# Softmax order, score order, gather order, first expert splits and attention loads in a two-layer diffusion step

### What does this kernel compute?

```python
def trunk_layer(x, cvec, ...):
    shift1, scale1, gate1, shift2, scale2, gate2 = adaln(cvec, w_ada, b_ada)
    h = rmsnorm(x, g_attn) * (1 + scale1) + shift1
    zf, zq, zk, zv, zp = split(h @ w_in)
    attn = dense_attention(...)            # prompt
    attn = neighbourhood_attention(...)    # sample: 4 rows of 64, cached context keys, relative bias
    gf, ga, gp = split(sigmoid(h @ w_gate + b_gate))
    x = x + gate1 * ((gf * fourier(zf) @ w_fourier + ga * attn @ w_attn + gp * pool(zp) @ w_pool) @ w_out)
    h2 = rmsnorm(x, g_ffn) * (1 + scale2) + shift2
    return x + gate2 * peer_ffn(h2, ...)

def peer_ffn(h, wq, keys, u, v):           # 8 heads, 128 x 128 experts, 16 picked per head
    s = scores of (h @ wq) against two sets of 128 keys per head
    sv, si = top_k(s, 16)
    top, pos = top_k(all sums of the two sets' best, 16);  eid = the expert numbers at pos
    act = gelu(u[eid] . h);  return sum(softmax(top) * act * v[eid])
```

### Which lines change?

Five orders are changed; the arithmetic is the same.

- The prompt's attention softmax and its first gate are done on VectorE ahead of `indexed(1)`, the expert indices of the sample's second block; ScalarE's `exps_top(1)` moves back accordingly.
- The prompt's first queries and scores, and the last two stages, are done one to two weight units sooner.
- GpSimd issues two u gathers, and then a v gather and a u gather in turn, in place of five u gathers first.
- In the last layer the first four expert units are split inside the prompt's routing: `whi` ahead of the wait for the top scores, `wlo` ahead of the row numbers.
- The four loads of the attention bias are strewn between weight pairs, and the mask is added to the bias at `U_WF`, eight units later than before.

```diff
-QUERY_P = {U_Q + KC + 2: ("qp", 0), U_Q + KC + 3: ("qp", 1), U_Q + KC + 5: ("sp", 0), U_Q + KC + 6: ("sp", 1)}
+QUERY_P = {U_Q + KC + 1: ("qp", 0), U_Q + KC + 2: ("qp", 1), U_Q + KC + 3: ("sp", 0), U_Q + KC + 4: ("sp", 1)}
...
-              U_Q, U_Q + 2, U_Q + 5, U_Q + 8, U_Q + 12, U_Q + 15]
+              U_Q, U_Q + 2, U_Q + 5, U_Q + 8, U_Q + 11, U_Q + 14]
...
-                pairs(U_IN + 12, U_GF, weights(a["w_in"], UW, 2))
+                pairs(U_IN + 12, U_IN + 14, weights(a["w_in"], UW, 2))
                 sp.dma_start(KCT, ...)
-                for b in range(2):
-                    for r2 in range(2):
-                        r = 2 * b + r2
-                        sp.dma_start(BIAS[64 * r2:64 * r2 + 64, b], toeplitz[...]).then_inc(att_landed, 16)
+                def bias_part(r):
+                    b, r2 = r // 2, r % 2
+                    sp.dma_start(BIAS[64 * r2:64 * r2 + 64, b], toeplitz[...]).then_inc(att_landed, 16)
+                bias_part(0)
+                pairs(U_IN + 14, U_GF, weights(a["w_in"], UW, 3))
+                bias_part(1)
                 sp.dma_start(VC.rearrange("p (h d) -> p h d", h=HEADS), ...)
                 sp.dma_start(GTB, ...)
...
-                pairs(U_GF, U_WF, weights(a["w_gate"], 0))
+                pairs(U_GF, U_GF + 2, weights(a["w_gate"], 0))
+                bias_part(2)
+                pairs(U_GF + 2, U_GF + 4, weights(a["w_gate"], 0, 1))
+                bias_part(3)
+                pairs(U_GF + 4, U_WF, weights(a["w_gate"], 0, 2))
...
                 pool.wait_ge(rowid_ready, l + 1)
-                for j in range(UBUF):
-                    gather_u(l, j)
+                gather_u(l, 0)
+                gather_u(l, 1)
                 pool.wait_ge(aux_done, AUX_USE["g", l, TS // 4 - 1] + 1)
                 for n in range(KEYS + AHEAD):
...
                     if n < KEYS:
                         gather_v(l, n)
+                    if n + 2 < UBUF:
+                        gather_u(l, n + 2)
                     if n >= AHEAD and n - AHEAD + UBUF < PICKS:
                         gather_u(l, n - AHEAD + UBUF)
...
                 exps_top(0)
-                exps_top(1)
                 exps_prompt(0)
                 sigmoid_prompt(0)
                 exps_prompt(1)
                 small_prompt("y", 0, four_done_p)
+                exps_top(1)
...
-                stage(U_Q + 12)
+                stage(U_Q + 11)
                 for j in range(2):
                     scores_prompt(j)
-                stage(U_Q + 15)
+                stage(U_Q + 14)
...
+                if last:
+                    for i in range(SLOTS):
+                        expert_hi_of(i)
                 act.wait_ge(topp_ready, l + 1)
                 act.activation(GATEA[:], GATEA[:], ACT.Exp).then_inc(expp_ready, 1)
-                for i in range(SLOTS):
-                    expert_hi_of(i)
+                if not last:
+                    for i in range(SLOTS):
+                        expert_hi_of(i)
...
-                    if u == U_GF:
+                    if u == U_WF:
                         bias_masked()
+                        dve.drain()
...
                 chosen(1)
-                indexed(1)
                 scores_softmax(0)
                 gate_prompt(0, "gf")
                 scores_softmax(1)
+                indexed(1)
                 gates(0)
...
                 dve.tensor_tensor(gatea, TOPP, TOPP[:, :, 0:1].to_broadcast([P, HEADS, TOPK]), ALU.subtract)
                 dve.drain().then_inc(topp_ready, 1)
+                if last:
+                    for i in range(SLOTS):
+                        expert_lo(i)
                 pick_places(PABPf, PLACE1P, PLACE2P, FAR_ROWP)
...
-                for i in range(SLOTS):
-                    expert_lo(i)
+                if not last:
+                    for i in range(SLOTS):
+                        expert_lo(i)
```

More of the change, by code:

```diff
@@ L621, in layer @@
                     sp.dma_start(t, a[src]).then_inc(sconst_landed, 16)
-                pairs(U_IN + 12, U_GF, weights(a["w_in"], UW, 2))
+                pairs(U_IN + 12, U_IN + 14, weights(a["w_in"], UW, 2))
                 sp.dma_start(KCT, a["cache_k"][bass.ds(l, 1)].rearrange("o p c n -> (o p) c n")).then_inc(att_landed, 16)
-                for b in range(2):
-                    for r2 in range(2):
-                        r = 2 * b + r2
-                        sp.dma_start(BIAS[64 * r2:64 * r2 + 64, b],
-                                     toeplitz[bass.ds(l, 1), :, :, (3 - r) * GRID:(7 - r) * GRID]
-                                     .rearrange("o q h n -> (o q) h n")).then_inc(att_landed, 16)
+                def bias_part(r):
+                    b, r2 = r // 2, r % 2
+                    sp.dma_start(BIAS[64 * r2:64 * r2 + 64, b],
+                                 toeplitz[bass.ds(l, 1), :, :, (3 - r) * GRID:(7 - r) * GRID]
+                                 .rearrange("o q h n -> (o q) h n")).then_inc(att_landed, 16)
+                bias_part(0)
+                pairs(U_IN + 14, U_GF, weights(a["w_in"], UW, 3))
+                bias_part(1)
                 sp.dma_start(VC.rearrange("p (h d) -> p h d", h=HEADS),
@@ L1162, in layer @@
                         modulation(l + 1, p)
-                act.wait_ge(topp_ready, l + 1)
-                act.activation(GATEA[:], GATEA[:], ACT.Exp).then_inc(expp_ready, 1)
                 def expert_hi_of(i):
@@ L1169, in expert_hi_of @@
                     act.activation(whi[:, i % SLOTS], raw[:, i % SLOTS], ACT.Copy).then_inc(expert_hi, 1)
-                for i in range(SLOTS):
-                    expert_hi_of(i)
+                if last:
+                    for i in range(SLOTS):
+                        expert_hi_of(i)
+                act.wait_ge(topp_ready, l + 1)
+                act.activation(GATEA[:], GATEA[:], ACT.Exp).then_inc(expp_ready, 1)
+                if not last:
+                    for i in range(SLOTS):
+                        expert_hi_of(i)
                 for n in range(KEYS):
@@ L2175, in layer, with expert_lo @@
                     stage(i)
+                def expert_lo(i):
+                    dve.wait_ge(expert_hi, l * EUNITS + i + 1)
+                    dve.tensor_tensor(wlo[:, i % SLOTS], raw[:, i % SLOTS], whi[:, i % SLOTS].bitcast(F32), ALU.subtract)\
+                       .then_inc(v_split if ORDER[i][0] == "v" else u_split, 1)
                 gatea = GATEA[:].rearrange("p (h k) -> p h k", h=HEADS)
```

### Where does the old version spend its time?

One profiled execution on the slowest core, in us unless ns is written; L12 is line 12 of the kernel. 1 busy time (PEld: TensorE's weight loads), 2 busy tenths in 40 slices (PEclk: granted clock), 3 DMA queues, 4 the chain that ended last, 5 costly groups with the idle time before them and its releaser, 6 DMA issues.

```text
span 2938.2 us, 41871 instructions
## 1 busy us (share of the span) xinstructions
PE 2585.6 (88%) x14564; PEld 2035.0 (69%) x14564; DVE 2275.4 (77%) x4265; ACT 1271.7 (43%) x2320; POOL 1287.3 (44%) x970
## 2 busy tenths in 40 slices
PE   5899888987999999999978898798499899999997
PEld 2566654655888888888855667366388788888886
DVE  3155778668999999999953565975789899999998
ACT  2233323543455555555533334155245455554554
POOL 3534623623444444444354364255154444444442
PEclk6999899997999999999989999999799999999998
DMA  8943546978999999999775444778499899999995
GB/s 265 304 155 136 185 167 198 278 236 348 357 362 371 377 364 378 359 374 373 296 225 198 160 158 151 234 232 231 147 390 369 330 375 359 377 351 367 368 365 206
DMA packets 263466, 842.92 MB, mean 287 GB/s; under 512 B 34656, under 2 KB 106016, under 8 KB 225696
## 3 DMA queue, kind: packets, MB, share of 16 engines
q1 hardware_dynamic: 185920, 568.93, 55.2%
q0 software_dynamic: 73728, 268.47, 22.7%
q10 hardware_dynamic: 3680, 3.98, 0.4%
HBM read 805.09 MB, written 39.95 MB: 288 GB/s over the span
## 4 chain that ended last, share of the span: by engine, by line
DVE 30%; issue 24%; DMA 15%; PE 12%; POOL 8%; DVEq 6%; ACT 3%; POOLq 0%; ACTq 0%; SPq 0%
DMA raw<-in_experts 13%; DVE wlo L2212 8%; POOL wlo L778 7%; DVE u L1932 7%; DVEq L2235 5%; PE acc L1284 5%; DVE u L1768 4%; DVE u L2223 3%; PE aux L1339 3%; PE acc L1301 3%; DVE u L1882 2%; ACT whi L1169 2%; DVE u L1879 2%; DMA gmat<-u 1%; DMA u<-in_v_rows,rowid 1%
## 5 line engine op out<-in xcount | busy, mean ns | idle before, releaser
L784 POOL DMA_INDIRECT u<-in_u_rows,rowid x256 | 475.8, 1859 | 834.1 <-DVE u L1932 713.7
L1672 PE MATMUL aux<-lt_hi,whi 128*128 128x256 f32 x2048 | 609.4, 298 | 128.2 <-DVE wlo L2212 128.0
L2212 DVE TENSOR_TENSOR wlo<-raw,whi 128x1024 fp32r<-128x1024 f32 x512 | 624.8, 1221 | 110.9 <-ACT whi L1169 75.6
L1169 ACT ACTIVATE whi<-raw 128x1024 fp32r<-128x1024 f32 x512 | 536.6, 1049 | 161.8 <-DMA raw<-in_experts 161.6
L1672 PE MATMUL aux<-lt_hi,wlo 128*128 128x256 f32 x2048 | 585.9, 286 | 0.0
L1672 PE MATMUL aux<-lt_lo,whi 128*128 128x256 f32 x2048 | 585.7, 286 | 0.0
L1672 PEld LDWEIGHTS aux<-lt_hi,whi 128*128 128x128 f32 x2048 | 398.0, 194 | 205.4 <-DVE wlo L2212 140.8
L778 POOL TENSOR_TENSOR wlo<-raw,whi 128x1024 fp32r<-128x1024 f32 x144 | 347.8, 2424 | 372.0 <-ACT whi L942 371.8
L1684 PE MATMUL acc<-whi,bt_hi 128*128 128x512 f32 x1024 | 402.2, 393 | 4.9 <-DVE bt_lo L2232 4.8
L1684 PE MATMUL acc<-wlo,bt_hi 128*128 128x512 f32 x1024 | 401.4, 392 | 0.0
L1672 PEld LDWEIGHTS aux<-lt_lo,whi 128*128 128x128 f32 x2048 | 399.0, 195 | 1.0
(11 more groups left out here) (214 smaller groups left out, 3745.4 us busy)
## 6 DMA issues: line engine op xcount, KB each, us to landing
raw<-in_experts SPq DMA_DIRECT2D x256, 1024.0 KB
u<-in_w_ada SPq DMA_DIRECT2D x64, 512.0 KB, 5.2
gmat<-u SPq DMA_DIRECT2D x32, 1024.0 KB, 8.2
z<-gmat SPq DMA_DIRECT2D x32, 1024.0 KB, 8.5
raw<-in_w_gate SPq DMA_DIRECT2D x24, 1024.0 KB, 8.1
raw<-in_w_gate SPq DMA_DIRECT2D x48, 512.0 KB, 4.5
raw<-in_w_ada SPq DMA_DIRECT2D x32, 512.0 KB, 6.3
raw<-in_w_in SPq DMA_DIRECT2D x16, 1024.0 KB, 6.0
```

What stands on the lines that cost most here:

```text
L784: pool.indirect_dma_start(UROWS[:, j % UBUF, :], None, a["u_rows"], bass.IndirectOffsetOnAxis(ap=ROWID[:, j:j + 1], axis=0))\
L1169: act.activation(whi[:, i % SLOTS], raw[:, i % SLOTS], ACT.Copy).then_inc(expert_hi, 1)
L1672: mm = pe.matmul(b[:, 0:TS], w[:, slot, c * P:(c + 1) * P], x[:, c, :], start=(c == 0 and i == 0), stop=(c == KC - 1 and i == 2))
L2212: dve.tensor_tensor(wlo[:, i % SLOTS], raw[:, i % SLOTS], whi[:, i % SLOTS].bitcast(F32), ALU.subtract)\
```

### How long did it take before?

| | |
|---|---|
| time, median of 3 | 2937.99 us (2925.01 to 2939.84) |
| profiled execution | 2939.97 us, span 2938.2 us |
| busy PE / DVE / ACT / POOL | 88% / 77% / 43% / 44% |
| HBM | 805.09 MB read, 39.95 MB written, 288 GB/s over the span |
| chain that ended last | DVE 30%, issue 24%, DMA 15%, PE 12%, POOL 8% |

### Faster or slower?

Run time went up by 0.78%.

The change made the kernel slower: 2958.49 us, median of five runs (2952.35 to 2971.56), against 2939.84 us (2925.01 to 2943.42) for the kernel before, a ratio, over all runs, of 1.0078 with a 95% interval of 1.0042 to 1.0113. The profiled execution has a span of 2956.3 us, 18.2 us over the one before.

What follows compares the result with a forecast made beforehand. It took waits at each layer's joints (TensorE behind `indexed(1)`, VectorE for the first v row, ScalarE for gate weights) and nearly saturated transfers as bounds; +1, 0, -7.5, -1 gave about -7 of 2938: 2931 us, range 2914 to 2946.

Steps and rivals of the forecast that it cites:

- Attention loads: ScalarE's 18.74 us wait for first gate weights: loads about 3 us sooner, mask gives back 2.5; net -0.5 us a layer.
- The mask: 4.43 us of idle-time VectorE work moves where a gate-tile-freeing merge waits behind it: 2.5 us a layer given back.
- Softmax order: TensorE's 10.04 us stall behind `indexed(1)` moves to the probabilities' transposes at L1401: about +0.5 us a layer.
- Expert start: VectorE's 6.43 us wait for the first v row: some 4 us sooner; 2.5 us kept in first layer, 5 in second.
- Scores sooner: Prompt's scores: their second half still ends with the pass's last unit, so nothing gained.
- The strongest way to slower: Later row numbers cost 4.6 us, delayed mask 4.4, saturated transfers swallow gains: some 13 us, near 2951; slower overall 0.09.

### Why was the prediction wrong?

**The main cause.** The kernel became 0.78% slower (1.0042 to 1.0113) because two of the five reorderings cost time ahead of the expert loops. The strewn attention loads with the later mask, alone, took 1.0049 of the time before (+14 us), and the softmax order, alone, 1.0033 (+10 us). The three other parts together took 1.0005. The forecast had 2931 us, a gain of 7 us.

**Attention loads: the wrong sign.** The prediction said that two of the four bias parts leave the queue ahead of the first gate weights, which then land 3 us sooner, and that the mask's new place gives back 2.5 us of it; net -0.5 us a layer. The first gate weights did come 2.0 us sooner (116.89 against 117.57, less the 1.3 us by which the whole kernel had started late). The step that failed was to stop there, and to put what the moved loads push back at nothing. The last pair of input weights came 4.5 us later and the second pair of gate weights 2.4 us later. Between 103 and 119 us the DMA engines are busy throughout (share 1.05), so a load that moves sooner pushes another back. The prediction also read the wait of ScalarE (18.74 us) and not that of TensorE. TensorE's long stall, 9.22 us, ended with a load of `in_w_ada`; it went, but the stall behind it, where TensorE needs an accumulator that ScalarE empties only behind its split of the third gate unit, grew from 2.11 to 5.85 us. In all, TensorE's stalls grew from 11.3 to 14.5 us there. With the strewn loads and the mask in a harmless place the sample's dense part was still 3.3 us longer in the first layer (3.4 in the second, where kernels with the same dense part differ by up to 3.0), and the kernel took 1.0042 of the time before (1.0021 to 1.0062). The strewn order also moved the 256 KB of cached keys, with the first bias part, ahead of the last input pair; which of the moved loads costs most, and whether the cost goes when ScalarE evacuates ahead of that split, was not tried.

The mask was right in kind, and near in size: moved alone it put the merge 2.0 us back (9.27 us behind the gate's sums, against 7.26), where 2.5 us were forecast, and the kernel took 1.0025 of the time before (1.0002 to 1.0047). That kernel's first layer stood 4.8 us longer ahead of the prompt's first matmul, more than the merge explains; the rest stays open.

The Trainium skill, page DMA: Bandwidth & Descriptors, section Queues, rings and completion order, says that on each DMA engine descriptors are consumed in ring order. The trace is in line with this: the second gate pair, issued 6.7 us behind a bias part, was one of those that came late.

**Softmax order: right place, wrong size.** The prediction saw that TensorE's stall would move from the freed bank to the transposes of the probabilities, and gave that +0.5 us a layer. With the softmax order alone the first stage's matmul came 3.4 and 3.5 us later behind the prompt's first matmul, in the change 5.9 and 4.0 us. Two terms were left out. First, VectorE itself: its work was counted as unchanged and no wait was put in, but it comes to the second scores before TensorE has made them, and waited 4.16 and 3.02 us there in the change (2.25 and 2.26 alone); the probabilities stand behind that wait. The wait was longest in the first layer of the change because the scores came late: TensorE reached the second scores 61.5 us behind the prompt's first matmul there, and 59.5 us with the softmax order alone. Second, TensorE's clock: after a stall of 13.42 us the next eight matmuls took 4.67 us in place of 3.60 (granted clock 0.62 from 1923 to 1937 us, 0.87 from 1937 to 1949). Slow matmuls followed the old stall too (5.60 us for eight), but most of them ran while VectorE was still making the probabilities, and they held the transposes back by 0.4 us at most; behind the new stall they stand between the probabilities and the selection that all stages wait for. With VectorE's wait taken away by putting only the second softmax back behind the indices, the probabilities came as soon as before (77.1 us from the prompt's first matmul, 77.0 before), the slow matmuls stayed, and the first stage was still 2.4 and 1.8 us late. That kernel's time, 1.0041 (1.0018 to 1.0063), is no better than with the whole order, so how the cost divides between the two is shown by the traces alone.

**Expert start: the first wait was not the loop's.** The prediction had the first v row some 4 us sooner and kept 2.5 us of it in the first layer and 5 us in the second. The first row did come sooner: in the first layer it was added 16.9 us after the row numbers in place of 22.5, in the second 16.0 in place of 22.8. But u rows and expert pairs now came later, and by the eleventh v row the first layer stood 83.2 us behind the row numbers in place of 83.1, so it kept nothing. In the second layer the eleventh row came 79.8 us behind the row numbers in place of 83.9, but the row numbers themselves came 4.8 us later (48.9 us behind the prompt's last matmul in place of 44.1): what was won was spent. The DMA engines are busy nearly throughout there (share 0.97 and 361 GB/s from 2150 to 2171 us). The step that failed was to keep a part of a wait that other transfers of the same full queue take over. The three parts alone measured 1.0005 (0.9986 to 1.0024), where -7.5 us was forecast.

**Scores sooner**, the prompt's queries and scores done one or two weight units earlier, were forecast as nothing, and nothing was seen: in the kernel with these three parts alone the last prompt matmul ended 1.7 us late in the first layer, where the kernel already stood 1.6 us behind at the first stage.

**The strongest way to slower** came near the outcome, 2951 us, but for other reasons, which is luck. It put 4.6 us on the later row numbers, of which 4.1 of 4.8 us were back by the eleventh row, and 4.4 us on the mask, which cost 2.0 us a layer at the merge; it put nothing on the strewn loads and nothing on the softmax order, which cost most.

### What carries over to other kernels?

A stall that is ended by another engine's long task is not removed by serving the stalled engine first: follow the next thing that it will need from the same engine, and see whether that has moved. In a stretch where the DMA engines are saturated, reordering loads moves a wait from one tile to another; add up the waits of all tiles of the stretch, not the one that is largest today, and add up those of the engine that sets the pace. Look at what stands in program order behind each load that will be late: here it was an evacuation that had no need of it. Before work is moved off an idle gap, read what the new neighbours wait for: a 4.4 us task that was free beside a wait cost 2 us of a merge that frees a tile for a load.

### What did the runs show of the hardware?

TensorE's granted clock was 0.50, its lower level of 1.2 GHz, throughout 119 to 130 us of the changed kernel, behind a stall of 5.41 us and around one of 5.85. The eight matmuls behind a 13.4 us stall took 4.50 to 4.98 us where eight take 3.60 at 2.4 GHz. So whether a stall's slow matmuls cost anything depended on what came behind them, which a count of idle time does not show. The Trainium skill, page TensorE: Matmul & The Clock Gate, section Part 1: The HAM clock gate, gives these two levels, and the traces agree.

The expert loop varies much between executions of the same instructions. In the six kernels here whose loop is that of the kernel before, itself among them, the time from the first layer's row numbers to the next layer's first unit was 781.8 to 799.5 us in one trace each, and from the prompt's last matmul of the second layer to the end 848.6 to 858.5 us (855.3 in the change). The first spread is larger than any single part of this change, and the -3.2 us at the end of the table of landmarks lies inside the second, so the landmarks ahead of the loops told more than the total of any one execution.
